# A hybrid block with sixteen experts on one core: the closing stage moved beside the last expert, and the router's choice in two passes

**Profiler page.** The page is one execution under the profiler, slowest core; times in us unless marked ns, Lnnn a source line. Parts: engine busy times, 40 slices in busy tenths (PEclk is TensorE's granted clock), DMA queues, the critical chain, the costliest instruction groups (busy, mean ns, idle before and its releaser), DMA issues.

```text
span 1806.0 us, 21583 instructions
## 1 busy us (share of the span) xinstructions
PE 1661.6 (92%) x8101; PEld 1380.1 (76%) x8101; DVE 1082.0 (60%) x1216; ACT 784.8 (43%) x952; POOL 277.9 (15%) x261
## 2 busy tenths in 40 slices
PE   8999999999999999999999899439999999999990
PEld 2787888888887888888788788338888888888870
DVE  3546455546313552354544645668988988998865
ACT  4633242423211511211211233327777777777752
POOL 1020202020000100011111100421312222221203
PEclk9999999999999999999999999669999999999995
DMA  8220000101131212234434523649999999999975
GB/s 336 88 70 24 24 24 18 36 24 30 30 87 36 59 44 69 70 102 126 130 109 134 165 100 110 249 133 361 396 400 396 389 397 399 388 394 400 388 270 198
DMA packets 148757, 325.29 MB, mean 180 GB/s; under 512 B 9008, under 2 KB 71120, under 8 KB 147664
## 3 DMA queue, kind: packets, MB, share of 16 engines
q1 hardware_dynamic: 144080, 307.55, 46.3%
q0 software_dynamic: 4608, 16.78, 3.7%
HBM read 299.13 MB, written 25.17 MB: 180 GB/s over the span
## 4 chain that ended last, share of the span: by engine, by line
PE 81%; DVE 10%; DMA 4%; ACT 2%; issue 2%; SPq 0%; POOL 0%; DVEq 0%; ACTq 0%; POOLq 0%
PE bank L1088 10%; PE bank L1090 10%; PE bank L1089 10%; PE bank L825 5%; PE bank L826 5%; PE bank L827 5%; PE bank L1002 5%; PE bank L1004 5%; PE bank L1003 5%; PE bank L736 3%; DMA r_v<-in_w_in 3%; PE bank L880 2%; PE bank L752 2%; DVE r_oa L1774 2%; PE bank L1025 2%
## 5 line engine op out<-in xcount | busy, mean ns | idle before, releaser
L1867 DVE TENSOR_TENSOR w_lo<-r_w,w_hi 128x2048 fp32r<-128x2048 f32 x186 | 424.3, 2289 | 61.8 <-ACT w_hi L1418 61.8
L1418 ACT CAST w_hi<-r_w 128x2048 fp32r<-128x2048 f32 x186 | 356.2, 1916 | 88.3 <-PE bank L1090 88.3
L1088 PE MATMUL bank<-w_hi,m_x 128*128 128x512 f32 x512 | 206.1, 403 | 0.0
L1090 PE MATMUL bank<-w_hi,m_x 128*128 128x512 f32 x512 | 200.9, 392 | 0.0
L1089 PE MATMUL bank<-w_lo,m_x 128*128 128x512 f32 x512 | 200.6, 392 | 0.0
L1523 DVE TENSOR_TENSOR wm<-r_v,wm 128x512 fp32r<-128x512 f32 x72 | 59.5, 830 | 191.1 <-ACT wm L1200 190.9
L1200 ACT CAST wm<-r_v 128x512 fp32r<-128x512 f32 x72 | 43.4, 621 | 290.4 <-DMA r_v<-in_w_in 209.6
L1002 PE MATMUL bank<-h_hi,wm 128*128 128x512 f32 x384 | 152.7, 398 | 0.0
L1003 PE MATMUL bank<-h_lo,wm 128*128 128x512 f32 x384 | 149.5, 389 | 0.0
L1004 PE MATMUL bank<-h_hi,wm 128*128 128x512 f32 x384 | 149.5, 389 | 0.0
L825 PE MATMUL bank<-h_hi,wz 128*128 128x512 f32 x352 | 142.8, 406 | 0.0
(11 more groups left out here) (334 smaller groups left out, 3372.7 us busy)
## 6 DMA issues: line engine op xcount, KB each, us to landing
r_w<-in_exp_w SPq DMA_DIRECT2D x192, 1024.0 KB, 7.8
r_v<-in_w_in SPq DMA_DIRECT2D x112, 256.0 KB, 3.0
r_c<-in_ada_w SPq DMA_DIRECT2D x16, 1024.0 KB, 5.3
r_v<-in_w_branch SPq DMA_DIRECT2D x24, 256.0 KB, 6.3
r_w<-in_ada_w SPq DMA_DIRECT2D x4, 1024.0 KB, 7.8
r_a<-in_x SPq DMA_DIRECT2D x8, 512.0 KB, 15.1
moe<-r_w SPq DMA_DIRECT2D x8, 512.0 KB, 4.0
r_v<-in_x SPq DMA_DIRECT2D x8, 512.0 KB, 4.9
```

Source lines behind the costliest of these rows:

```text
L1088: nc.tensor.matmul(bank[:], x_hi, whi[to][:, k, cut], start=first, stop=False)
L1090: mm = nc.tensor.matmul(bank[:], x_lo, whi[to][:, k, cut], start=False, stop=last)
L1418: nc.scalar.copy(whi[slot(u)], raw[slot(u)]).then_inc(hi_done, 1)
L1867: nc.vector.tensor_tensor(wlo[slot(u)], raw[slot(u)], whi[slot(u)].bitcast(F32), ALU.subtract).then_inc(lo_done, 1)
```

**Timings so far.**

| what | value |
|---|---|
| time, median of three | 1806.81 us |
| the profiled execution, its time and its span | 1808.17 us, 1806.0 us |
| TensorE busy | 1661.6 us, 92% |
| VectorE busy | 1082.0 us, 60% |
| ScalarE busy | 784.8 us, 43% |
| GpSimd busy | 277.9 us, 15% |
| granted TensorE clock, mean | 0.958 of full |
| closing scale (L1924) from 1757 us on, 8 of them, mean | 2320 ns |
| closing add on GpSimd (L2057), 4 of them, mean | 2344 ns |

**Computes.**

```python
def expert_choice_moe(h, router_w, w13, w2):
    cap = CAPACITY_FACTOR * t_len // N_EXPERTS          # 2 * 1024 / 16 = 128
    affinity = jax.nn.softmax((h @ router_w).astype(jnp.float32), axis=-1)
    gate, idx = lax.top_k(affinity.transpose(0, 2, 1), cap)
    xe = jax.vmap(lambda hb, ib: hb[ib])(h, idx)
    a, b = jnp.split(jnp.einsum('becd,edf->becf', xe, w13), 2, axis=-1)
    y = jnp.einsum('becf,efd->becd', jax.nn.silu(a) * b, w2) * gate[..., None].astype(h.dtype)
    return jax.vmap(lambda ib, yb: jnp.zeros((t_len, d), yb.dtype).at[ib.reshape(-1)].add(yb.reshape(-1, d)))(idx, y)

y_lat, _, _ = token_mix(h_lat, s_f, s_b, lat_chunks, *mix_params)
x = x + g1 * rmsnorm(y_lat, norm_w[l, 1])
m_lat = expert_choice_moe(modulate(rmsnorm(x, norm_w[l, 2]), sh2, sc2), router_w[l], exp_w13[l], exp_w2[l])
x = x + g2 * rmsnorm(m_lat, norm_w[l, 3])
```

**Change tried.** In the schedule, each tile's `y` is evicted from PSUM first (`y_evict`), then the turn of the tile before it, and its norms behind that; the logits of the last tile but one come ahead of the last turn. The choice runs in two passes. The first takes twelve rounds of eight without indices and leaves the values as they stand after 0, 4, 8 and 12 rounds in the four groups of 32 lanes; the second takes four rounds with indices on all 128 lanes at once. The lists are turned on VectorE and the halves brought together by copies between lane groups, without TensorE. The first gather takes its rows straight from `idx`.

At the end, the sums are loaded behind the scatter of the last expert but one, and all eight tiles are closed as if they were complete, beside and behind the last expert's products. The 128 rows that the last expert adds to are gathered from `moe_dram` and from `x1_dram`, the expert's result is added to them from PSUM, they are closed by themselves, and a scatter writes them over the output rows once all tiles are stored. The product of a tile with `rows[:, 3]` is made before its root is known, and one instruction scales and adds `x1`. GpSimd takes roots and issues the indirect transfers only.

```diff
@@ -195,10 +195,10 @@
             steps += [("ada_sum", ADA_AT[q])]
     steps += [("out_split", 1), ("m_split", 0), ("out_split", 2), ("m_split", 1), ("out_split", 3)]
     for t in range(NT):
-        steps += [("y", t)] + ([("m_split", t + 2)] if t + 2 < NT else []) + [("y_norm", t)]
-        steps += [("h2_turn", t - 1)] if t else []
+        steps += [("y", t)] + ([("m_split", t + 2)] if t + 2 < NT else []) + [("y_evict", t)]
+        steps += ([("h2_turn", t - 1)] if t else []) + [("y_norm", t)]
         steps += [("logits", t - 2)] if t > 1 else []
-    steps += [("h2_turn", NT - 1), ("logits", NT - 2), ("logits", NT - 1), ("router",), ("router_turn",), ("choose",), ("choose_turn",)]
+    steps += [("logits", NT - 2), ("h2_turn", NT - 1), ("logits", NT - 1), ("router",), ("router_turn",), ("choose",)]
     return steps
 
 
...
@@ -349,10 +349,12 @@
         psumm = sb("psumm", [P, NT])
         prob_turn = r_v[:, 2944:3072].rearrange("p (t h e) -> p h t e", t=4, h=2)
         lanes = 2 * NE
-        aff, aff2 = r_v[0:lanes, 0:HALF], r_v[0:lanes, HALF:2 * HALF]
-        topv, topf, topv_back, topf_back = (r_v[0:lanes, 1024 + CAP * i:1024 + CAP * (i + 1)] for i in range(4))
-        topi = r_v[0:lanes, 1024 + 4 * CAP:1024 + 5 * CAP].bitcast(U32)
-        two_v, two_i = (r_v[:, 1664 + 64 * i:1728 + 64 * i] for i in range(2))
+        spread = [r_v[:, at:at + HALF] for at in (0, 512, 4096)]
+        early_v = r_v[:, 1024:1120]
+        topv, topf, topv_back, topf_back = (r_v[:, 1152 + 32 * i:1184 + 32 * i] for i in range(4))
+        four, turned = r_v[:, 1152:1280], r_v[:, 1280:1408]
+        topi = r_v[:, 1408:1440].bitcast(U32)
+        meet = r_v[:, 1440:1504].rearrange("p (w l) -> p w l", w=2)
         first_wins = sb("first_wins", [P, NE], U8)
         gates = sb("gates", [P, NE])
         idx = sb("idx", [P, NE], U32)
...
@@ -380,7 +382,9 @@
         gcur = sb("gcur", [P, 1])
         icur = sb("icur", [P, 1], U32)
         icur2 = sb("icur2", [P, 1], U32)
-        fin = [r_b[:, 1024 * i:1024 * (i + 1)] for i in range(8)]
+        fin = [r[:, 1024 * i:1024 * (i + 1)] for r in (r_h, r_b) for i in range(4)]
+        prod = [r_v[:, 0:1024], r_v[:, 2048:3072], r_w[:, 5 * UNIT:5 * UNIT + 1024]]
+        row_sum, row_x1 = (r_w[:, 4 * UNIT + 1024 * i:4 * UNIT + 1024 * (i + 1)] for i in range(2))
 
         banks = [stack.enter_context(nc.psum_tensor(f"bank{i}", [P, 512], F32)) for i in range(8)]
         G = Psum(banks[0:4], sem("g_full"), dict(act=sem("g_drained_act"), dve=sem("g_drained_dve")))
...
@@ -710,16 +711,21 @@
                 load_block(i + 1, BLOCK)
             load_block(NE - 1, LAST)
 
-            sp.wait_ge(lo_done, at(NE - 1, len(LAST)))
             sp.wait_ge(x1_stored, 16 * NT)
-            sp.dma_start(x1_again, x1_dram.rearrange("(t p) n -> p t n", p=P)).then_inc(x1_back, 16)
-            sp.wait_ge(sc_done, 16 * NE)
+            sp.wait_ge(lo_done, at(NE - 1, 4))
+            sp.dma_start(x1_again[:, 0:4, :], x1_dram[0:HALF, :].rearrange("(t p) n -> p t n", p=P)).then_inc(x1_back[0], 16)
+            sp.wait_ge(lo_done, at(NE - 1, 6))
+            sp.wait_ge(used, at(NE - 1, 4))
+            sp.wait_ge(sc_done, 16 * (NE - 1))
             for t in range(NT):
                 sp.dma_start(fin[t], moe_dram[t * P:(t + 1) * P, :]).then_inc(d_x[t], 16)
+                if t >= 4:
+                    sp.dma_start(x1_again[:, t, :], x1_dram[t * P:(t + 1) * P, :]).then_inc(x1_back[t - 3], 16)
             for t in range(NT):
-                sp.wait_ge(f_out[t % 2], t // 2 + 1)
+                sp.wait_ge(f_out, t + 1)
                 sp.dma_start(out[0, t * P:(t + 1) * P, :], fin[t]).then_inc(d_out, 16)
             sp.wait_ge(d_out, 16 * NT)
+            sp.wait_ge(rows_out, 16)
             sp.wait_ge(d_zero, 16 * NT)
             for j in range(2):
                 sp.wait_ge(d_h2[j], 8 * NT)
...
@@ -1116,7 +1116,9 @@
                 if j == 0:
                     pe.wait_ge(y_drained, e * 2 + 2)
                 pe.wait_ge(lo_done, at(e, u) + 1)
-                products(banks[7], ht_hi, ht_lo, j, 0, to)
+                mm = products(banks[7], ht_hi, ht_lo, j, 0, to)
+                if isinstance(e, int) and e == NE - 1 and j == 3:
+                    mm.then_inc(b_first, 1)
                 products(banks[5], ht_hi, ht_lo, j, 1, to).then_inc(used, 1)
 
             def expert(e):
...
@@ -1135,9 +1137,10 @@
                             turn_hidden(e, 1)
 
             turn_gathered(0, 0)
-            turn_gathered(0, 1)
             for u in range(LEAD):
                 unit_a(0, u, u, u, None)
+                if u == 0:
+                    turn_gathered(0, 1)
             expert(0)
             with pe.Fori(0, NE - 2) as i:
                 expert(i + 1)
...
@@ -1388,6 +1391,8 @@
                             act.wait_ge(d_h2[t % 2], 16 * (t // 2))
                             act.wait_ge(*G.filled(("h2_turn", t - 2, 1)))
                         nc.scalar.copy(ybuf[t % 2][:, n * HALF:(n + 1) * HALF], bank[:]).then_inc(G.freed(key), 1)
+                elif kind == "y_norm":
+                    t = st[1]
                     act.wait_ge(*G.drained(("y", t, 1)))
                     nc.scalar.activation(flat, ybuf[t % 2], ACT.Square, scale=1.0 / math.sqrt(D),
                                          accum_out=ss[:, t:t + 1]).then_inc(y_ss, 1)
...
@@ -1484,15 +1489,22 @@
             split(NE - 1, 6)
             split(NE - 1, 7)
             hidden(NE - 1, 0)
-            hidden(NE - 1, 1)
-            for j in range(2):
-                result(NE - 1, at(NE - 1, len(LAST)), j)
-
-            for t in range(NT):
+
+            def tile_square(t):
                 act.wait_ge(d_x[t], 32)
-                nc.scalar.activation(o_sb[:].rearrange("p a b -> p (a b)"), fin[t], ACT.Square, scale=1.0 / math.sqrt(D),
+                nc.scalar.activation(flat, fin[t], ACT.Square, scale=1.0 / math.sqrt(D),
                                      accum_out=ss[:, 16 + t:17 + t]).then_inc(f_ss, 1)
                 act.wait_ge(f_ss, t + 1)
+
+            tile_square(0)
+            tile_square(1)
+            hidden(NE - 1, 1)
+            for t in range(2, NT):
+                tile_square(t)
+            for j in range(2):
+                act.wait_ge(row_summed, j + 1)
+                nc.scalar.activation(flat[:, j * HALF:(j + 1) * HALF], yb[:, j * HALF:(j + 1) * HALF], ACT.Square,
+                                     scale=1.0 / math.sqrt(D), accum_out=ss[:, j:j + 1]).then_inc(f_ss, 1)
 
 
         @block.vector
...
@@ -1833,30 +1845,42 @@
                                             psumm[:].rearrange("p (h t o) -> p h t o", h=2, o=1).to_broadcast([P, 2, 4, NE]),
                                             ALU.mult).then_inc(r_prob, 1)
                 elif kind == "router_turn":
-                    nc.vector.tensor_copy(aff, take(G, st)[0:lanes, :]).then_inc(G.freed(st), 1)
+                    nc.vector.tensor_copy(spread[0][0:lanes, :], take(G, st)[0:lanes, :]).then_inc(G.freed(st), 1)
                     dve.wait_ge(*G.drained(st))
                 elif kind == "choose":
 
-                    a, b = aff, aff2
-                    for r in range(CAP // 8):
+                    group = lambda q: slice(32 * q, 32 * q + 32)
+                    for r in range(12):
+                        q = r // 4
+                        v8 = early_v[group(q), 8 * r:8 * r + 8]
+                        a = spread[0 if r % 4 == 0 else 1 + r % 2][group(q), :]
+                        b = spread[0][group(q + 1), :] if r % 4 == 3 else spread[2 - r % 2][group(q), :]
+                        step(nc.vector.max(v8, a))
+                        step(nc.vector.match_replace(b, v8, a, -1.0))
+                    a = spread[0]
+                    for r in range(4):
                         v8, i8 = topv[:, 8 * r:8 * r + 8], topi[:, 8 * r:8 * r + 8]
                         step(nc.vector.max(v8, a))
-                        nc.vector.max_index(i8, v8, a)
-                        step(nc.vector.match_replace(b, v8, a, -1.0))
-                        a, b = b, a
-                    nc.vector.tensor_copy(topf, topi)
+                        step(nc.vector.max_index(i8, v8, a))
+                        if r < 3:
+                            b = spread[2 - r % 2]
+                            step(nc.vector.match_replace(b, v8, a, -1.0))
+                            a = b
                     nc.vector.tensor_copy(topv_back, topv[:, ::-1])
-                    nc.vector.tensor_copy(topf_back, topi[:, ::-1]).then_inc(chosen, 1)
-                elif kind == "choose_turn":
-                    v_first, v_second = two_v[:, 0:NE], two_v[:, 3 * NE:4 * NE]
-                    i_first, i_second = two_i[:, 0:NE], two_i[:, 3 * NE:4 * NE]
-                    nc.vector.tensor_copy(two_v, take(G, st + (0,))[:, 0:4 * NE])
-                    step(nc.vector.tensor_copy(two_i, take(G, st + (1,))[:, 0:4 * NE]))
```

(111 more changed lines are left out.)

**Forecast.** Experts bound by TensorE stay; TensorE's standstill at the choice, ended by GpSimd's weight rounding, shrinks 11 us, and the serial closing at the end 22 us: 1806.8 - 11 - 22 = 1774 us, range 1767 to 1782.

**Outcome.** Faster: a run takes 1.6% less time than it did.

The changed kernel takes 1776.57 us, the median of four runs (1776.42 to 1776.94), against 1806.96 us before on the same chip: a ratio of 0.9837, 95% interval 0.9823 to 0.9851. That is 30.4 us less, where 33 were forecast, and inside the stated range of 1767 to 1782. The profiled execution took 1776.59 us, with a span of 1774.7; the profiled one before was, at 1808.17 us, 1.2 us above its median.

What follows compares the result with a forecast made beforehand.

Steps and rivals of the forecast that it cites:

- The end: From the products' end to the kernel's end: sums closed from about 1750, tiles done near 1775, end 1784 against 1806; 22 us gained.
- The scatter that closes the span: Last step of the kernel, behind the waits for the stores: one scatter of about 5.5 us.
- The allowance of 1 us for the rounding of the last hidden values: In the last expert: 1 us allowed because this rounding now stands behind two early tiles on VectorE and ScalarE.
- The choice: From the logits to the first gather: gather issued near 1184.8 in place of 1195.81 us; 11 us gained.
- GpSimd and not the list ending it: At the first gather: list ready near 1183.5, GpSimd rounding six weight tiles to 1183.7, so GpSimd sets the issue near 1184.8.
- The sizes in the choice: Sixteen old rounds take 34.5 us; twelve without index search and four on all lanes take about 26 us.
- A term that was on the path: Ahead of the choice: one tile's logits, half of 6.85 us, leave the chain to the ready list.
- The experts: The experts other than the last, bound by TensorE: their stretch stays as it was.

Runs made afterwards that it cites:

- the kernel with the longer issue: The change with the sixth of the first six weight remainders made by VectorE right behind the indices, not by GpSimd; 1779.43 us, ratio 0.9850.

**Why the prediction was right, and where it missed.**

- **Main cause.** The kernel became faster because TensorE stood still for less time at two places, above all at the end. From the last product to the end of the span passed 46.33 us before and 24.58 after, which is 21.75 of the 31.3 us between the two spans. From the last eviction of the output projection to the first gather passed 60.42 and 52.07 us, 8.35 less. With the new choice and the old closing the kernel took 1798.64 us, against 1776.57 with both.
- **The end, forecast as 22 us.** It held, in size and in nearly all of its steps. The first tile of sums was worked on 9.9 us ahead of the last product (forecast: 10), the tiles were done 14.5 us behind it (15), the last expert's rows 17.0 (17.5), and the span ended 24.6 behind it (24). The scatter that closes the span was put at 5.5 us without a row for it; it took 5.1 from its issue (1769.58) to the end. The wait for the stores ahead of it took 2.5 us, where the forecast leaves 0.8 for it and the finish. Two sources of the gain were seen apart: with the closing in its new form (a tile's product ahead of its root, one instruction that scales and adds, no addition on GpSimd), but behind the last scatter, the kernel took 1786.29 us and 36.63 us from the last product to the end. So 9.9 us come from the form and 12.1 from the place beside the last expert.
- **What the form is.** Before, GpSimd made every other addition, in 2.36 us, and VectorE's scaling that met it took 3.37 us in place of 1.28. The Trainium skill, page "SBUF — State Buffer", section "Who interferes with whom", says that a VectorE instruction with two inputs in SBUF and a GpSimd instruction that reads SBUF exclude each other for the whole of the one that came first. The trace before agrees: the addition ran from 1775.90 to 1778.26, the scaling from 1775.98 to 1779.35, so 1.1 us of it lie behind the addition, about one scaling of 1.28 us. The new form has no such addition. Its roots on GpSimd take 1.57 us in place of 0.57 where they run beside VectorE's passes, and VectorE waited about half a us for them at two of the late tiles (0.48 and 0.54).
- **The allowance of 1 us for the rounding of the last hidden values** (they are rounded behind two early tiles of the closing), which shows in none of the forecast's terms, was not needed. VectorE was done with the rounding at 1744.37, and TensorE's one gap in the last expert was 1.45 us, as before.
- **The choice, forecast as 11 us, measured 8.35.** This is the step that missed: "GpSimd and not the list ending it", with the gather at 1184.8 us. It went out at 1187.20. GpSimd's six remainders of weights (the subtractions that form `w_lo`) ended at 1183.99 us, near the 1183.7 forecast, but they did not set the issue of the gather directly. They held a copy on VectorE that belongs to the making of the list of indices: it took 1.59 us and ended with GpSimd's last remainder. Behind it stood 2.1 us of list work (to 1186.10) and 1.1 of waits up to the issue. With one remainder moved from GpSimd to VectorE, behind the first gathered rows, the copy took 0.18 us and the gather came 1.42 us nearer. Even then the indices were ready only 49.55 us behind the last eviction, where 48.1 were forecast (its 1183.5 us), and the six remainders of the change end at 48.86. So of the 2.7 us that are missing 1.4 are the held copy, and 1.2 a list that was longer than forecast.
- **The sizes in the choice.** Sixteen rounds took 34.4 us before; twelve rounds of 1.50 and four of 2.32 (the last without its blanking) take 26.5, against 26 forecast. The stretch ahead of the first round shrank by 1.5 us, where the terms of the forecast give 2.6 to 2.8: half of 6.85 us of logits, less one eviction of 0.6 to 0.8. The trace has both of these, and one thing more: TensorE now waits 0.82 us for the last turn's eviction, which the logits that moved used to cover. From the last round to the gather it grew from 3.7 to 4.8 us: the held copy ate what the turn on VectorE saved.
- **A term that was on the path and is worth nearly nothing.** Moving one tile's logits off the chain was counted toward the ready list. With the old order of the output stage put back alone, the first round starts 1.5 us later, yet the gather stands at 52.18 us behind the eviction in place of 52.07, because GpSimd has then finished and the copy is free.
- **The experts**, forecast to stay as they were, took 0.94 us less. From the gather to the last product passed 562.36 to 562.92 us in six kernels with the new choice, the change among them, and 566.95 where the gathered rows came late. With both turns of the gathered rows put back ahead of the first product it was 562.90, so the order of the turns is not shown to be the reason. The first products ran at the low granted clock (0.50, that is 1.2 of 2.4 GHz) for 4.5 us before and 4.0 after. The cause of the 0.94 us stays open.

**What to carry to other kernels.**

Where work at the end of a kernel needs the sum of all parts, close everything as if the last part added nothing, beside that part, and redo by themselves the few rows that it touches; here that was 12 of the 22 us that the end lost, and it costs one gather from each of two tensors, and a last scatter that waits for the stores. Before counting on a shorter VectorE chain, look at what GpSimd runs beside it: a copy of 0.18 us can wait until GpSimd's instruction ends, here 1.4 us longer, and the chain's end then lies behind GpSimd's end plus all that follows the copy. Work taken off such a chain ahead of that copy is worth little until GpSimd's part shrinks too: here 1.5 us of it gave 0.1.

**What the runs showed of the hardware.**

- Not every VectorE instruction is held by GpSimd. Beside the same six remainders the searches kept their length: MAX8 on 32 lanes took 0.68 to 0.69 us throughout, with 0.68 for the first of them, which ran ahead of the remainders. Only the copy at the end waited, with 1.59 us. In three other kernels with the same choice and six remainders the copy took 1.66, 1.46 and 1.27 us, each time up to the end of GpSimd's work (within 0.1 us), and 0.18 us in the three kernels where GpSimd was done.
- MAX8 takes 0.68 us on 32 lanes and 0.69 to 0.70 on 128: four states of a search side by side in lane groups cost as much as one.
- The issue of a gather by GpSimd took 1.26 us, and 2.27 beside a subtraction of 128x2048 on VectorE. TensorE could turn the gathered rows 4.4 us behind the start of the issue, and only 8.4 us behind it in the kernel with the longer issue, where a megabyte of weights was also requested 1.2 us behind its start; these two were not run apart.
- The runs of the six kernels of the experiments spread by 1.3 to 5.3 us, where those of the change had spread by 0.5; the profiled ones differ ahead of all edits, by 5.0 us at the first eviction of `y`. A difference of one or two us in the median of such runs says little. The stretches between the marks repeat better: to 0.4 us from the last eviction to the gather among the four kernels in which the copy was held, to 0.6 us through the experts where the gathered rows came in time, and to 0.8 us from the last product to the end among the five with the early closing (24.56 to 25.40).
